# A decoder trunk on eight cores: twelve more buffers for loaded weight pieces in the late stages

**Profiler page.** The page is one execution under the profiler, slowest core; times in us unless marked ns, Lnnn a source line. Parts: engine busy times, 40 slices in busy tenths (PEclk is TensorE's granted clock), DMA queues, the critical chain, the costliest instruction groups (busy, mean ns, idle before and its releaser), DMA issues.

```text
span 408.9 us, 5163 instructions; the slowest of 8 cores (397.8 to 408.9 us)
## 1 busy us (share of the span) xinstructions
PE 362.2 (89%) x1901; PEld 308.4 (75%) x1901; DVE 291.6 (71%) x458; ACT 247.9 (61%) x345; POOL 79.7 (20%) x87
## 2 busy tenths in 40 slices
PE   0899986939997999998997999999979989989993
PEld 0899864939897999996875877788758768666772
DVE  1679315999979932557888876855798877878794
ACT  4677745523064115658768766666878887958871
POOL 1000005952007100337665211000030000000000
PEclk9999996867887788888887899999989999999998
DMA  7999999217922202340237999893999999999961
GB/s 190 320 315 329 331 297 288 102 59 167 168 76 83 73 26 79 105 156 0 68 124 214 262 267 264 251 326 80 227 258 245 333 339 327 315 309 347 319 220 51
DMA packets 25993, 84.93 MB, mean 208 GB/s; under 512 B 4167, under 2 KB 5591, under 8 KB 25968
## 3 DMA queue, kind: packets, MB, share of 16 engines
q1 hardware_dynamic: 24928, 81.45, 66.1%
q0 software_dynamic: 1040, 3.15, 3.4%
HBM read 84.12 MB, written 0.76 MB: 208 GB/s over the span
## 4 chain that ended last, share of the span: by engine, by line
PE 44%; issue 28%; DMA 10%; DVE 10%; ACT 4%; POOL 3%; SPq 0%; DVEq 0%; POOLq 0%; ACTq 0%
PE ps L348 9%; PE ps L350 9%; PE ps L349 9%; DMA raw<-in_xn 5%; PE ps L625 4%; PE ps L691 3%; DMA raw<-in_memT 2%; DVE w_l L1258 2%; DMA raw<-in_xT 2%; DMA raw<-in_wk 2%; DVE cm_k L1384 2%; PE ps L703 1%; PE ps L674 1%; PE ps L704 1%; PE ps L675 1%
## 5 line engine op out<-in xcount | busy, mean ns | idle before, releaser
L1258 DVE TENSOR_TENSOR w_l<-raw,w_h 128x1024 fp32r<-128x1024 f32 x78 | 96.8, 1269 | 28.6 <-ACT w_h L973 28.0
L973 ACT ACTIVATE w_h<-raw 128x1024 fp32r<-128x1024 f32 x80 | 83.0, 1056 | 32.4 <-PE ps L350 20.2
L1256 DVE SCALAR_TENSOR_TENSOR w_l<-raw,sm,w_h 128x1024 fp32r<-128x1024 f32 x40 | 50.1, 1281 | 11.1 <-ACT w_h L971 10.8
L971 ACT ACTIVATE w_h<-raw,sm 128x1024 fp32r<-128x1024 f32 x40 | 45.3, 1150 | 14.0 <-DMA raw<-in_w 8.3
L348 PE MATMUL ps<-xh,w_h 128*128 128x512 f32 (+2 forms) x112 | 40.8, 365 | 6.4 <-DVE ch L1331 6.4
L350 PE MATMUL ps<-xh,w_l 128*128 128x512 f32 (+2 forms) x112 | 39.8, 355 | 0.0
L349 PE MATMUL ps<-xl,w_h 128*128 128x512 f32 (+2 forms) x112 | 39.7, 355 | 0.0
L348 PE MATMUL ps<-w_h,aT_h 128*128 128x512 f32 x76 | 31.2, 410 | 1.6 <-DVE w_l L1256 1.5
L348 PEld LDWEIGHTS ps<-xh,w_h 128*128 128x128 f32 x112 | 24.1, 215 | 9.5 <-DVE ch L1331 7.0
L522 POOL TENSOR_TENSOR rsb<-ssb,half_neg 128x1 f32<-128x1 f32 x3 | 1.7, 562 | 150.2 <-DVE ssb L1551 150.2
L348 PE MATMUL ps<-w_h,hidT_h 128*128 128x512 f32 x64 | 25.7, 401 | 5.2 <-DVE w_l L1258 3.1
(11 more groups left out here) (270 smaller groups left out, 884.6 us busy)
## 6 DMA issues: line engine op xcount, KB each, us to landing
raw<-in_w SPq DMA_DIRECT2D x64, 512.0 KB, 11.7
raw<-in_in_t SPq DMA_DIRECT2D x10, 512.0 KB, 7.9
raw<-in_wk SPq DMA_DIRECT2D x8, 512.0 KB, 7.8
raw<-in_xT SPq DMA_DIRECT2D x8, 512.0 KB, 7.2
raw<-in_xn SPq DMA_DIRECT2D x8, 512.0 KB, 7.4
raw<-in_wout SPq DMA_DIRECT2D x8, 512.0 KB, 5.3
raw<-in_wv SPq DMA_DIRECT2D x8, 512.0 KB, 5.6
raw<-in_wq SPq DMA_DIRECT2D x8, 512.0 KB, 5.5
```

The lines of the kernel that those rows point to most:

```text
L971: A(w_h[s][:, :], src, ACT.Copy, scale=smc(gain, k)).then_inc(hi_done, 1)
L973: A(w_h[s][:, :], src, ACT.Copy).then_inc(hi_done, 1)
L1256: V.scalar_tensor_tensor(low, src, smc(gain, k), high.bitcast(F32), ALU.mult, ALU.subtract).then_inc(lo_done, 1)
L1258: V.tensor_tensor(low, src, high.bitcast(F32), ALU.subtract).then_inc(lo_done, 1)
```

**Timings so far.**

| what | value |
| --- | --- |
| runs of the kernel | 404.29, 404.85, 406.92 us; median 404.85 us |
| span of the profiled execution, slowest core (core 7) | 408.9 us |
| spans of the eight cores in it | 397.8 to 408.9 us |
| PE, DVE, ACT, POOL busy on core 7 | 89%, 71%, 61%, 20% of the span |
| DMA queue of the weight pieces | 81.45 MB, 66.1% of 16 engines' span |

**Computes.**

```python
def reference(x, mem, ...):                       # x 1024x1024, mem 256x1024, one layer
    h = rms_norm(x, mix_pre_g)
    u_pool, u_conv, q, kv, gate_logits = split(h @ w_in)
    mix = concat([pool_mixer(u_pool), conv_mixer(u_conv), nsa_mixer(q, kv, gate_logits)]) @ w_out
    x = x + rms_norm(mix, mix_post_g)
    h, m = rms_norm(x, xa_pre_g), rms_norm(mem, mem_g)
    qx, km, vm = h @ xa_wq, m @ xa_wk, m @ xa_wv   # 4 heads of 256
    o = softmax(qx km^T) @ vm
    x = x + rms_norm(o @ xa_wo, xa_post_g)
    h = rms_norm(x, mlp_pre_g)
    y = square(relu(h @ mlp_w1)) @ mlp_w2          # hidden width 4096
    return x + rms_norm(y, mlp_post_g)
```

**Modification.** The late stages get twelve further raw buffers (numbers 12 to 23), at addresses whose older tensors have been read for the last time. Buffers 12 to 16 are used from the output projection on, 17 to 23 by the MLP's pieces alone. Each has a wait ahead of its first use, in `wait_slot_left`: 12 and 13 for all row maxima of the attention, 14 and 15 for its last product with the values, 16 for the low part of its output, 17, 18 and 20 for the cross-attention scores, 19 for the transposed probabilities, 21 to 23 for the cross-attention's product with its values. The round of buffers is: 0, 1, 2, 6, 7, 8, 12, 13, 9, 10, 11, 14, 15, 16 for the first fourteen late pieces, then the one whose last piece is the oldest. The order of the pieces, their splits and the matmuls stay. The semaphores of the three output blocks, one set for each block before, are now one set whose counts go on from block to block.

```diff
 MLP = [e for n in ("w10", "w11", "w20", "w12", "w21", "w13", "w22", "w23") for e in many(n, 8)]
-LATE = (WOUT[:5] + [("memT2", 0), ("memT2", 1), WOUT[5]] + WV[:2] + WOUT[6:] + WV[2:4] + many("wq", 8) + WV[4:] + many("wo", 8) + MLP)
-PIECES = EARLY + MIDDLE + LATE
+LATE = (WOUT[:5] + [("memT2", 0), ("memT2", 1), WOUT[5]] + WV[:2] + WOUT[6:] + WV[2:4] + many("wq", 8) + WV[4:] + many("wo", 8))
+PIECES = EARLY + MIDDLE + LATE + MLP
...
-RAW_KB = [172, 176, 180, 88, 92, 96, 64, 68, 80, 72, 76, 84]
+RAW_KB = [172, 176, 180, 88, 92, 96, 64, 68, 80, 72, 76, 84, 141, 145, 88, 100, 113, 149, 153, 36, 32, 28, 16, 20]
 SPLIT_KB = [184, 192, 64, 72, 80, 40, 48, 56]
...
     for part, rs, ss in ((EARLY, (0, 1, 2, 3, 4, 5), (0, 1, 2, 3, 4)), (MIDDLE, (0, 1, 2), (0, 1)),
-                         (LATE, (0, 1, 2, 6, 7, 8, 9, 10, 11), (0, 1, 5, 6, 7))):
+                         (LATE, (0, 1, 2, 6, 7, 8, 12, 13, 9, 10, 11, 14, 15, 16), (0, 1, 5, 6, 7)),
+                         (MLP, (0, 1, 2, *range(6, 24)), (0, 1, 5, 6, 7))):
         unused = order_r - 0.5
         for piece in part:
...
-        bo = [{n: sem(f"bo{s}_" + n) for n in ("in", "half", "ss", "sq", "rs", "x", "ss2", "rs2", "tr", "hh", "hl")} for s in range(3)]
+        bo_each = {"in": 16, "half": 1, "ss": 2, "sq": 2, "rs": 1, "x": 2, "ss2": 1, "rs2": 1, "tr": 2, "hh": 2, "hl": 2}
+        bo = {n: sem("bo_" + n) for n in bo_each}
+
+        def bo_nth(n, s, k):
+            return s * bo_each[n] + k
+
         xa = {n: sem("xa_" + n) for n in ("q_ev", "q_tr", "xq", "s", "max", "exp", "pn", "tr", "pt",
...
+        def wait_slot_left(eng, slot):
+
+            if slot < 12:
+                eng.wait_ge(at_["qk"], QPK * (len(SUB) - (slot < 9)))
+            elif slot < 14:
+                eng.wait_ge(at_["max"], QPK * len(SUB))
+            elif slot < 16:
+                eng.wait_ge(at_["pv"], TILE0[-1])
+            elif slot < 17:
+                eng.wait_ge(at_["o_l"], 2)
+            elif slot < 19 or slot == 20:
+                eng.wait_ge(xa["s"], 1)
+            elif slot == 19:
+                eng.wait_ge(xa["tr"], 1)
+            else:
+                eng.wait_ge(xa["pv"], 2)
+
         def wait_raw_free(eng, piece):
 
             slot, before = RAW[piece]
             if before is None:
                 if slot >= 6:
-
-                    eng.wait_ge(at_["qk"], QPK * (len(SUB) - (slot < 9)))
+                    wait_slot_left(eng, slot)
             elif before[0] in SQUARED:
                 eng.wait_ge(squared, SQ_NO[before])
             elif before[0] in UNSPLIT:
@@ -426,7 +448,7 @@
...
-                sp.wait_ge(bo[2]["x"], hf + 1)
+                sp.wait_ge(bo["x"], bo_nth("x", 2, hf + 1))
...
             for s in range(3):
-                b = bo[s]
                 if s == 0:
                     pool.wait_ge(at_["pv"], TILE0[-1])
-                    pool.dma_start(resid[0][:, :], a["x_own"]).then_inc(b["in"], 16)
+                    pool.dma_start(resid[0][:, :], a["x_own"]).then_inc(bo["in"], 16)
                 else:
-                    pool.wait_ge(bo[s - 1]["x"], 2)
-                pool.dma_start(gain_post[:, :], a[("mix_post_g", "xa_post_g", "mlp_post_g")[s]].partition_broadcast(P)).then_inc(b["in"], 16)
-                pool.wait_ge(b["sq"], 1)
-                pool.tensor_tensor(rsb[:, s, 0:1], ssb[:, s, 0:1], half_neg[:, 0:1], ALU.pow).then_inc(b["rs"], 1)
+                    pool.wait_ge(bo["x"], bo_nth("x", s - 1, 2))
+                pool.dma_start(gain_post[:, :], a[("mix_post_g", "xa_post_g", "mlp_post_g")[s]].partition_broadcast(P)).then_inc(bo["in"], 16)
+                pool.wait_ge(bo["sq"], bo_nth("sq", s, 1))
+                pool.tensor_tensor(rsb[:, s, 0:1], ssb[:, s, 0:1], half_neg[:, 0:1], ALU.pow).then_inc(bo["rs"], 1)
                 if s < 2:
-                    pool.wait_ge(b["ss2"], 1)
-                    inv_rms(ssb[:, s, 2:3], rsb[:, s, 1:2], b["sq"], 2, b["rs2"])
+                    pool.wait_ge(bo["ss2"], s + 1)
+                    inv_rms(ssb[:, s, 2:3], rsb[:, s, 1:2], bo["sq"], bo_nth("sq", s, 2), bo["rs2"])
 
 
         @block.tensor
```

More of the change, by code:

```diff
@@ L745, in compressed_values, with first_rows @@
                 last.then_inc(cp["vc"], 1)
-            def first_rows(name, out, lh, ll, high, low):
+            def first_rows(name, out, lh, ll, high, low, n=1):
                 piece_ready((name, 0))
@@ L751, in first_rows @@
                 halves = [slice(hf * HALF, (hf + 1) * HALF) for hf in range(2)]
-                pe.wait_ge(high, 1)
+                pe.wait_ge(high, n)
                 for cs in halves:
@@ L755, in first_rows @@
                     nc.tensor.matmul(out[:, cs], lh[:, 0, :], lo[:, cs], start=False, stop=False)
-                pe.wait_ge(low, 1)
+                pe.wait_ge(low, n)
                 for cs in halves:
@@ L778, in last_rows @@
                     if hf == 0:
-                        ins.then_inc(bo[s]["half"], 1)
+                        ins.then_inc(bo["half"], 1)
                 ins.then_inc(used, 2)
@@ L819, in next_input @@
                 for hf in range(2):
-                    pe.wait_ge(bo[s]["x"], hf + 1)
+                    pe.wait_ge(bo["x"], bo_nth("x", s, hf + 1))
                     for k in range(4 * hf, 4 * hf + 4):
                         last = nc.tensor.transpose(pair(1)[:, k * P:(k + 1) * P], resid[s + 1][:, k * P:(k + 1) * P], ident[:, :])
-                    last.then_inc(bo[s]["tr"], 1)
+                    last.then_inc(bo["tr"], 1)
             def memory_values(k, tiles=range(MT)):
@@ L847, in _ @@
             next_input(0)
-            first_rows("wq", pair(0), aT_h, aT_l, bo[0]["hh"], bo[0]["hl"])
+            first_rows("wq", pair(0), aT_h, aT_l, bo["hh"], bo["hl"])
             for k in range(1, 8):
                 piece_ready(("wq", k))
-                pe.wait_ge(bo[0]["hl"], k // 4 + 1)
+                pe.wait_ge(bo["hl"], k // 4 + 1)
                 row_product("wq", k, pair(0), aT_h[:, k, :], aT_l[:, k, :], False, k == 7)
@@ L893, in up @@
                     if f == 0:
-                        pe.wait_ge(bo[1]["hl"], k // 4 + 1)
+                        pe.wait_ge(bo["hl"], bo_nth("hl", 1, k // 4 + 1))
                     if f >= 2 and k == 0:
@@ L901, in hidden_transposed @@
                 if f == 0:
-                    pe.wait_ge(bo[1]["hl"], 2)
+                    pe.wait_ge(bo["hl"], bo_nth("hl", 1, 2))
                 else:
@@ L912, in down @@
                     row_product(f"w2{f}", k, pair(2), hidT_h[f % 2][:, k, :], hidT_l[f % 2][:, k, :], f == 0 and k == 0, False)
-            first_rows("w10", pair(0), aT_h, aT_l, bo[1]["hh"], bo[1]["hl"])
+            first_rows("w10", pair(0), aT_h, aT_l, bo["hh"], bo["hl"], bo_nth("hl", 1, 1))
             up(0, range(1, 8))
@@ L1130, in output_squares @@
                     if hf == 0:
-                        act.wait_ge(bo[s]["half"], 1)
+                        act.wait_ge(bo["half"], s + 1)
                     else:
@@ L1134, in output_squares @@
                     cs = slice(hf * HALF, (hf + 1) * HALF)
-                    A(junk[:, cs], src[:, cs], ACT.Square, scale=D ** -0.5, accum_out=ssb[:, s, hf:hf + 1]).then_inc(bo[s]["ss"], 1)
+                    A(junk[:, cs], src[:, cs], ACT.Square, scale=D ** -0.5, accum_out=ssb[:, s, hf:hf + 1]).then_inc(bo["ss"], 1)
             def next_hi(s):
-                b = bo[s]
                 for hf in range(2):
-                    act.wait_ge(b["tr"], hf + 1)
+                    act.wait_ge(bo["tr"], bo_nth("tr", s, hf + 1))
                     A(aT_h[:, 4 * hf:4 * hf + 4, :], pair(1)[:, hf * HALF:(hf + 1) * HALF].rearrange("p (k c) -> p k c", k=4),
-                      ACT.Copy).then_inc(b["hh"], 1)
-                act.wait_ge(b["ss"], 2)
-                sum_squares(resid[s + 1][:, :], ssb[:, s, 2:3], junk[:, :], b["ss2"])
+                      ACT.Copy).then_inc(bo["hh"], 1)
+                act.wait_ge(bo["ss"], bo_nth("ss", s, 2))
+                sum_squares(resid[s + 1][:, :], ssb[:, s, 2:3], junk[:, :], bo["ss2"])
             his(("wv", 1), ("wv", 3))
@@ L1152, in _ @@
             act.wait_ge(used, USE_NO["wq", 7])
-            act.wait_ge(bo[0]["rs2"], 1)
+            act.wait_ge(bo["rs2"], 1)
             A(q_x[:, :], pair(0), ACT.Copy, scale=rsb[:, 0, 1:2]).then_inc(xa["q_ev"], 1)
@@ L1183, in relu_squared @@
                 if f == 0:
-                    act.wait_ge(bo[1]["rs2"], 1)
+                    act.wait_ge(bo["rs2"], 2)
                 if f >= 2:
@@ L1543, in output_added @@
             def output_added(s, src):
-                b, x = bo[s], resid[s + 1]
-                dve.wait_ge(b["in"], 32 if s == 0 else 16)
+                x = resid[s + 1]
+                dve.wait_ge(bo["in"], bo_nth("in", s, 32))
                 halves = [slice(hf * HALF, (hf + 1) * HALF) for hf in range(2)]
                 for hf, cs in enumerate(halves):
-                    dve.wait_ge(b["ss"], hf + 1)
```

(11 more changed lines are left out.)

**Effect.** Run time went down by 1.3%.

The changed kernel took 400.67 us (median of 4 runs, 398.16 to 401.58) beside 404.64 us of the kernel before (404.29 to 406.92, 4 runs). The ratio is 0.9871, with a 95% interval of 0.9827 to 0.9915: 1.3% faster. Forecast were 398.5 us, between 394.5 and 403.5 us. Some executions of a kernel run some per cent longer than the others, with cores of one die at a lower clock: the times here are medians of all executions, the ratios and their intervals leave those out.

A forecast was written before the change was run, and what follows sets the result against it. The prediction took the supply of weight pieces to bound the MLP: 404.85 us, minus 6.5 for the MLP, plus 0.5 for the hold-up, gave about 398.5 us with rounding, between 394.5 and 403.5 us.

The forecast's parts named there:

- That the supply of pieces bounds the MLP: In the MLP, weight pieces and not TensorE set the pace; ScalarE waits 8.3 us for the first matrix's landings.
- The size of that gain: MLP stage forecast at 95.5 us, 6.5 us less than before.
- the lower clock at the MLP's beginning: In the MLP, expected with hidden-layer waits and ScalarE's relu and square to keep some of the at most 10 us.
- the waits of the hidden layer: MLP waits for the transposed hidden layer, expected with clock and ScalarE work to keep some of the 10 us.
- The 10 us bound: In the MLP, 415 matmuls and transposes take 92 us at the fed pace, not 102, so at most 10 us return.
- How far the queue gets ahead: Ahead of the MLP, 7 more pieces landed at 301 us, 11 us of transfers, covering the MLP's deficit.
- The hold-up at the attention's end: Weight pieces wait for the attention's end at 236.6 us; last wout piece lands about 5 us later, costing 0.5 us.
- Hidden behind products with memory: At the attention's end, all of the late wout landing's delay beyond 0.5 us was to be hidden behind these products.

**Why the prediction was right, and which of its terms were off.**

**The cause of the measured outcome.** The MLP was fed too slowly, and the added buffers keep the weight queue running up to its beginning and over it. In the kernel before 10 of the MLP's 64 pieces had been issued and 6.8 had landed when it began, and 20 us later 14.9; after the change about 22 were issued and 10.2 landed, and 20 us later 21.2. From the 32nd to the 48th piece both take 1.63 us a piece. So the lead is won by then, about half of it ahead of the MLP and half in its first 20 us, and it stays: the last piece lands 87.9 us into the MLP instead of 98.4 us, and the MLP takes 96.6 us instead of 105.8 us. That the lead does it, and not the greater number of buffers in the rest of the MLP, is shown by a run with all 21 buffers in which the ninth piece and those behind it were held until the MLP's input was there: its MLP took 104.8 us, its last piece landed at 97.4 us, and the kernel was 0.8% slower than before, about the 3.3 us of its longer output block (the stretch from the attention's end to the first residual).

Against the gain stand 3.1 us of a longer output block and 0.5 us in the cross-attention; the stages add up to 5.6 us in the mean of the cores. The time is that of the slowest core, and the spans of the cores lie 8 us apart: the kernel came out 4.0 us faster, 400.67 against 404.64 us. That the forecast, 398.5 us, lies so near is in part luck: it had 2.7 us too little for the MLP and 2.6 us too little for the output block, and these cancel. Its terms add up to 398.85 us, not 398.5.

**That the supply of pieces bounds the MLP** was right. On the slowest core ScalarE waited 8.3 us for landings of the first matrix's pieces, and the same 415 matmuls and transposes went from 102 to 92 us. The Trainium skill says in "Perfetto Trace Analysis", section "Identifying the Most-Contended Engine", that matmul busy time is a poor measure of how near TensorE is to its limit. This trace agrees: before, it read 95.5 of 102 us busy, and 10 us could be had all the same; the count of matmuls in a fed stretch showed them. Not every core got there: on two of eight the last landing still comes 7.2 us ahead of the end, as before the change.

**The size of that gain** was put at 6.5 us, 95.5 us being left of 102, and the two traces show 9.2 us. I had kept back 3.5 us for the lower clock at the MLP's beginning and for the waits of the hidden layer. The 10 us bound itself was reached on the slowest core, where TensorE was busy in 91.8 of 92 us; why those waits cost nothing there was not tried.

**How far the queue gets ahead** was the step that was right in direction and half wrong in size: I expected 7 more pieces landed at the MLP's beginning, and there were 3.5 more (10.25 against 6.75). The held-up queue starts late. The fourth wv piece lands 11.3 us behind the attention's end instead of 3.8 us ahead of it. The queue is then full (311 GB/s instead of 242 on the slowest cores) and catches up, so that the first eight MLP pieces are there at 60.1 us behind the attention's end instead of 62.9 us. What the count of landed pieces at that moment leaves out is the rest of the lead, the pieces already issued: in the ten microseconds ahead of the MLP the cores move 309 GB/s in the mean, 265 before, and in the ten behind its beginning 316 instead of 233.

**The hold-up at the attention's end** was the step that failed most: 0.5 us forecast, 3.1 us measured (4.3 us on cores 0 to 3 of a second chip). The landing of the last wout piece was as forecast, 5.2 us behind the attention's end on the slowest core, and by itself it cost about what was forecast: the first half of the output products was done 8.9 us behind the attention's end in the mean, 8.3 before. But I followed that piece alone. Behind it wait two wv pieces, the third and the fourth, beside x_own and the gain of the norm, which GpSimd issues at the same moment; the fourth wv piece lands 11.4 us behind the attention's end on the slowest core. ScalarE works in program order, so the sum of squares of the output block stood behind the split of that piece: ScalarE waited 1.67, 0.55 and 3.52 us for three landings, and the two halves of that sum began 3.2 and 2.4 us after their products were done. In the mean of the cores the sum began 12.4 us behind the attention's end, 8.3 before. "Hidden behind products with memory" holds for TensorE, but the residual hangs on ScalarE. On one core of eight it was the gain that came last, landed at 14.8 us. With the three late-opening buffers, numbers 14 to 16, left to the MLP the output block was back at 12.6 us, and with all twelve left to it at 12.0 us; both have the joined semaphores, so these cost nothing there. The Trainium skill says in "DMA: Bandwidth & Descriptors", section "Issuing engines are not separate DMA queues", that transfers issued by different engines run on the same 16 DMA engines and interleave. The trace agrees: behind the last wout piece, landed at 4.1 us in the mean, come the third wv piece (5.8 us), x_own (7.8), the fourth wv piece (11.3) and the gain (11.9), 7.8 us for these four transfers of 512 KB, where four at the full rate are 6.3 us.

**Is the hold-up lost in the end?** Hardly, where the transfers bound the MLP. On a second chip, which granted 0.98 in the MLP, the kernel with buffers 14 to 16 left to the MLP took 402.09 us and the changed one 401.62 us (ratios to the kernel before 0.9834 and 0.9852): it saves 3.2 us in the output block and gives back 1.8 us in the MLP, since with 11 buffers its queue idles later on, at 87 instead of 315 GB/s on core 0; 0.98 of the clock was granted in both. The rest, 1.4 us, is smaller than these runs can tell. On a chip that granted about 0.92 TensorE bound the MLP on many cores, and the two variants without the hold-up were faster than the kernel before (ratios 0.9897 and 0.9928), while the one that had it and lacked buffers 17 to 23 was not (1.0024).

**What the prediction did not have in its sum** is TensorE's clock. The first traces grant 0.98 in the MLP, which means that it ran nearly all of the time at the higher of its levels, 2.4 GHz. On another chip, the third, that granted 0.82 the changed kernel took 418.02 us, 0.9% more than the kernel before (interval of the ratio 1.0056 to 1.0132). Its MLP took 109.2 us, and its last piece landed 20.4 us ahead of the end, where it is 7.2 to 8.7 us in the mean at 0.98. TensorE sets the pace there, the head start is worth little, and the 4 us longer output block (16.1 us) remains. From the second chip to this one, by the executions behind the ratios, the kernel before lost 10.0 us (405.2 to 415.2) and the changed one 18.5 us (399.9 to 418.5). That the kernel before has a slack in its MLP there, in which the lower clock hides, is argued from this and from its last landing 7.4 us ahead of the end at 0.98; it was not traced at 0.82. The Trainium skill, in "TensorE: Matmul & The Clock Gate", section "Seeing it yourself", tells of a limiter that takes a whole die to 13/16 of the clock, 1.95 GHz. The third chip agrees with it, with 0.80 to 0.84 in the MLP on its eight cores; the traces at 0.98 do not, at the same or a denser work, and where cores of the second chip were granted less over the run in its traces of the changed kernel, they were two of a die (0.90) and not all four.

**What to carry to other kernels.**

Count, at the beginning of a stage that is bound by loads, how many pieces are issued and how many have landed; added buffers pay by what they let the queue do before that point, and only up to where the next engine sets the pace. When a queue issues in order, an added buffer that opens late holds back everything behind it: follow the last of the held pieces, not the first, and follow it through every engine that works in program order. A change that takes away a wait for transfers leaves TensorE to set the pace, and is then worth what its clock leaves of it, so compare it on chips that grant different clocks.

**What the runs showed of the hardware.**

Three chips granted 0.98, about 0.92 and 0.82 of the clock in the same MLP, and for the changed kernel, run at the first and the last of these, the sign went with it: ratios of 0.9871 and 0.9852 at 0.98, and 1.0094 at 0.82.

The trace has 16 landing reports for a piece, and ScalarE's split begins behind the last of them (at 262.07 and 262.09 us for the second piece below). They drift apart. In the MLP of the kernel before the first and last report of a piece are 3.1 us apart in the mean of its pieces and cores, after the change 4.0 us, and on one core of the second chip 7.2 us with the changed kernel; a 512 KB piece by itself takes 1.58 us of the full queue, at the 332 GB/s of the kernel before. These are the landing reports of three pieces in a row on core 2 of the changed kernel, in us of its span:

```
piece   first of 16   last of 16   spread
wq 7       254.70       257.33      2.63
wv 4       257.27       262.07      4.80
wv 5       259.99       263.32      3.33
```

One report was late, 15 of the 16 of wv 4 being there at 258.75 us, and ScalarE waited 3.6 us for that piece; the next was whole 1.3 us later.
